# Two attention stages: ScalarE's exponentials ahead of its copies, and in one of them another TensorE order and outputs divided by four

## The chip, the cores and the metric

The kernel runs on one core of a Trainium2 chip. The metric is the device time of one execution in microseconds (us); the median of three runs before the change is 3328.13 us, from 3325.01 to 3331.58. Less is better.

## What is computed

Two transformer blocks run one after the other on 1024 tokens of width 1024, in float32. The change touches two attentions of the second block:

```
# window attention: 8 heads of 64, a band of 128 keys back, one sink per head
logits = where(valid, q @ k.T * 64**-0.5 + bias, -1e30)
m = maximum(max(logits), sink)
p = exp(logits - m);  denom = sum(p) + exp(sink - m)
out = (p / denom) @ v

# sparse attention: 8 heads of 64, up to 256 selected keys of those before each token
score = sum over index heads of iw * relu(iq @ ik.T);  keys kept = top 256 of score
logits = where(kept and causal, (q @ w_uk) . c_kv * 64**-0.5 + bias, -1e30)
out = softmax(logits) @ c_kv @ w_uv
```

## The kernel before

The program is a row of stages, each a block with one instruction list per engine; a stage begins when the one before has ended on all engines. Inside a block the order of an engine's list is the order in which it works, and semaphores hold an instruction until what it needs is there. The function `unrolled(n, stages)` (L1678) writes such a list: in round m it emits, for each pair (lag, step) in the order given, step(m - lag). The change edits these pairs.

**Window attention** (`window_attention`, L2195). A unit u is half a head, four tiles of 128 queries, so there are 16 units. A unit passes these steps:
- `scores(u)` on TensorE (PE, L2298): queries times keys, in a high and a low part, into one of two pairs of PSUM banks;
- `logits(u)` on VectorE (DVE): scale and bias (L2413), a share of another stage's tie-breaking (`tie`, `pick`: among them the scan at L2388), the maximum (L2419), the shift (L2422);
- `weights(u)` on ScalarE (ACT): four exponentials (L2336), the exponential of the sinks (L2339); in even units the rounding of the next head's queries (`round_q`, L2330), in units 6, 10 and 14 a mask (L2348);
- `turn_p(u)` on TensorE: 7 or 8 transposes (L2308) into the only set of PSUM banks for them;
- `copy_turned(u)` on ScalarE (L2355): from there to SBUF;
- `values(u)` on TensorE (L2319), and `output(u)` on VectorE (L2432 to L2438), which divides four tiles at once.

TensorE's round is scores(m), turn_p(m - 1), values(m - 2). Two waits in turn_p matter:

```
pe.wait_ge(p_done, QT * (u + 1))   # the exponentials of unit u
reached(pe, pT_done, u)            # copies 0 .. u - 1: the banks are free
```

**Sparse attention** (`sparse_attention`, L2940). A step works on one tile of 128 queries; tile i (0 to 7) of a head has i + 1 blocks of 128 keys, and there are 64 tiles n. The steps have the same names: `scores` (L3044), `logits` (L3135, the addition of the bias at L3139, the maximum at L3142; a correction of the bias once a head, L3131), `weights` (L3094), `turn_p` (L3057), `copy_turned` (L3107), `values` (L3068), `output` (reciprocal L3147, division L3151, one tile at a time). The transposed weights have one set of PSUM banks here, too, the scores have two, and the weights three buffers. TensorE also makes the next head's keys behind the scores of tiles 0 and 3 (L3022). ScalarE copies them behind the exponentials of tiles 1 and 3 (`copy_keys`, L3082), and behind those of tile 3 it also splits the next head's keys and rounds its queries (`split_head`, L3087, L3089); GpSimd then subtracts twice (L3011, L3015) to get the low parts. The scores of tile 5 wait for the second copy of keys.

## Time and profile before

| what | us |
|---|---|
| median of the runs | 3328.13 |
| time of the profiled execution | 3328.47 |
| its span in the trace | 3326.8 |
| window attention, first transposes to last (from 1904.6 us) | 91.4 |
| sparse attention, first scores to last products (2024 to 2196 us) | 172 |

In the trace, times are counted from the start of the span. PE is TensorE's matrix work, DVE VectorE, ACT ScalarE, POOL GpSimd. A line of a timeline has the start, the duration, the engine, the line of the program, the operation with what it writes and reads, and in brackets how long the engine stood idle before it and what ended that. Several like instructions stand in one line with a count; where an engine pipelines, their durations overlap, and the next start tells when it was free.

### The profile page before, as it was taken

The numbers are of one execution on the slowest core, as the hardware profiler recorded it, in microseconds if no ns is written. First come the engines' busy times: TensorE is split into PE (matmuls) and PEld (weight loads), VectorE is DVE, ScalarE is ACT, GpSimd is POOL, SyncE is SP. The second block draws the span as 40 slices with busy tenths as digits, with TensorE's granted clock in tenths as the row PEclk, the third lists the DMA queues.
The fourth block names the chain that finished last, engine by engine and source line by source line (L and its number), as shares of the span: only waits on it lengthen the run. The fifth ranks groups of instructions, "written<-read, shape, count | busy, mean of one in ns | idle before, by whom it ended". The sixth has DMA issues, their size and how long they took to land. (4 is left out here: it accounts for less than half of the span.)

```text
span 3326.8 us, 40637 instructions
## 1 busy us (share of the span) xinstructions
PE 2959.2 (89%) x15957; PEld 2530.1 (76%) x15957; DVE 1848.2 (56%) x2924; ACT 1027.7 (31%) x1466; POOL 908.3 (27%) x304
## 2 busy tenths in 40 slices
PE   4969998799999999979677577989999899999996
PEld 3869897787888888867566576889779688888885
DVE  7627765555555455562588776864335533333336
ACT  5414543232221222231456354633222211111111
POOL 1213331112333233340123412221121233333333
PEclk9989998799999999989788778999999999999998
DMA  6733323411111111101223322230101111111111
GB/s 231 266 90 71 75 70 131 159 35 49 51 38 63 38 50 38 63 26 62 70 79 123 91 59 61 54 113 25 57 20 70 64 41 48 50 50 50 50 50 51
DMA packets 112339, 240.06 MB, mean 72 GB/s; under 512 B 53524, under 2 KB 72471, under 8 KB 99015
## 3 DMA queue, kind: packets, MB, share of 16 engines
q1 hardware_dynamic: 107175, 220.70, 20.5%
q10 hardware_dynamic: 4320, 14.29, 1.3%
q0 software_dynamic: 704, 3.15, 0.3%
q8 instruction: 95, 1.56, 0.2%
q14 instruction: 45, 0.37, 0.0%
HBM read 202.58 MB, written 38.67 MB: 73 GB/s over the span
## 5 line engine op out<-in xcount | busy, mean ns | idle before, releaser
L1019 PE MATMUL psum<-h_hi,w_hl 128*128 128x512 f32 x2432 | 759.1, 394 | 16.6 <-DVE ffn_relu L1596 12.8
L1008 POOL TENSOR_TENSOR w_hl<-w_raw,w_hl 128x2048 fp32r<-128x2048 f32 x65 | 324.3, 4989 | 877.2 <-ACT w_hl L1002 877.2
L1019 PEld LDWEIGHTS psum<-h_hi,w_hl 128*128 128x128 f32 x2432 | 457.9, 189 | 118.2 <-issue 18.4
L1036 PE MATMUL psum<-w_hl,ffn_a_hi 128*128 128x512 f32 x1600 | 498.1, 392 | 6.3 <-DVE residual L1359 6.3
L1019 PE MATMUL psum<-h_lo,w_hl 128*128 128x512 f32 x1216 | 476.5, 392 | 0.0
L449 PE MATMUL psum<-w_hl,h_hi 128*128 128x256 f32 (+1 forms) x1920 | 353.4, 287 | 29.0 <-POOL w_hl L412 14.6
L1036 PEld LDWEIGHTS psum<-w_hl,ffn_a_hi 128*128 128x128 f32 x1600 | 301.2, 188 | 73.6 <-DVE residual L1359 6.8
L1002 ACT ACTIVATE w_hl<-w_raw 128x2048 fp32r<-128x2048 f32 x65 | 124.5, 1915 | 695.3 <-PE psum L1036 357.9
L412 POOL TENSOR_TENSOR w_hl<-w_raw,w_hl 128x2048 fp32r<-128x2048 f32 (+1 forms) x39 | 184.0, 4718 | 547.7 <-ACT w_hl L404 547.7
L449 PEld LDWEIGHTS psum<-w_hl,h_hi 128*128 128x128 f32 x1920 | 305.5, 196 | 30.9 <-issue 15.6
L1036 PE MATMUL psum<-w_hl,ffn_a_lo 128*128 128x512 f32 x800 | 313.8, 392 | 0.0
L449 PE MATMUL psum<-h_hi,w_hl 128*128 128x512 f32 (+1 forms) x864 | 256.6, 382 | 37.8 <-POOL h_lo L2845 18.0
L1359 DVE TENSOR_TENSOR residual<-residual,psum 128x512 f32<-128x512 f32 x176 | 120.3, 687 | 289.0 <-PE psum L1036 288.9
L449 PE MATMUL psum<-w_hl,h_lo 128*128 128x256 f32 (+1 forms) x960 | 274.6, 286 | 0.0
L1019 PEld LDWEIGHTS psum<-h_lo,w_hl 128*128 128x128 f32 x1216 | 229.3, 189 | 50.8
L1605 DVE TENSOR_TENSOR residual<-residual,psum 128x512 f32<-128x512 f32 x256 | 172.6, 685 | 132.3 <-PE psum L1036 132.3
L449 PEld LDWEIGHTS psum<-h_hi,w_hl 128*128 128x128 f32 x864 | 161.7, 194 | 68.8 <-POOL h_lo L2845 18.5
L1596 DVE TENSOR_SCALAR ffn_relu<-psum,ffn_b_up 128x512 f32<-128x512 f32 x64 | 46.5, 749 | 285.3 <-POOL ffn_a_lo L1570 158.2
L449 PEld LDWEIGHTS psum<-w_hl,h_lo 128*128 128x128 f32 x960 | 187.9, 196 | 0.0
L1346 DVE SCALAR_TENSOR_TENSOR ffn_u<-ffn_raw,ffn_conv,ffn_u 128x1024 f32<-128x1024 f32 x88 | 181.0, 2117 | 0.0
L1036 PEld LDWEIGHTS psum<-w_hl,ffn_a_lo 128*128 128x128 f32 x800 | 150.5, 188 | 33.5
L449 PE MATMUL psum<-h_lo,w_hl 128*128 128x512 f32 (+1 forms) x432 | 164.4, 380 | 0.0
(375 smaller groups left out, 5078.4 us busy)
## 6 DMA issues: line engine op xcount, KB each, us to landing
w_raw<-in_w_up SPq DMA_DIRECT2D x38, 1024.0 KB, 4.8
w_raw<-in_w_down SPq DMA_DIRECT2D x27, 1024.0 KB, 4.9
ada_w<-in_w_ada ACTq DMA_DIRECT2D x26, 512.0 KB, 4.5
w_raw<-in_w_in_T SPq DMA_DIRECT2D x12, 1024.0 KB, 6.8
ada_w<-in_w_ada SPq DMA_DIRECT2D x22, 512.0 KB, 5.0
w_raw<-in_xa_wkv SPq DMA_DIRECT2D x8, 1024.0 KB, 5.2
w_raw<-in_w_in_G SPq DMA_DIRECT2D x8, 648.0 KB, 5.6
p1G<-sb_stage SPq DMA_DIRECT2D x16, 324.0 KB, 3.5
```

What stands on the lines that cost most here:

```text
L412: pool.tensor_tensor(self.k.w_lo[s][:, 0:n], self.k.w_raw[s][:, 0:n], self.k.w_hi[s][:, 0:n].bitcast(F), ALU.subtract)\
L449: mm = pe.matmul(out, lhs, rhs, start=t == 0 and p == 0, stop=t == KT - 1 and p == 2)
L1002: act.activation(self.k.w_hi[s][:, :], self.k.w_raw[s][:, :], ACT.Copy)\
L1008: pool.tensor_tensor(self.k.w_lo[s][:, :], self.k.w_raw[s][:, :], self.k.w_hi[s][:, :].bitcast(F), ALU.subtract).then_inc(self.k.wsem["w_r ...
L1019: m = pe.matmul(k.bank[b][:, :], w[:, t * CW + f * P:t * CW + (f + 1) * P], h[:, t, half * 512:half * 512 + 512], start=t == 0 and w is w_ ...
L1036: m = pe.matmul(k.bank[4 + out % 4][:, :], a[f][:, tile * P:(tile + 1) * P], w[:, f * D + half * 512:f * D + half * 512 + 512], start=f == ...
L1346: dve.scalar_tensor_tensor(out=u[s][:, v, :], in0=raw[s][:, v, j:j + S], scalar=co, in1=u[s][:, v, :], op0=ALU.mult, op1=ALU.add)\
L1359: dve.tensor_tensor(k.x[:, tile, cols], k.x[:, tile, cols], k.bank[4 + o % 4][:, :], ALU.add)\
L1596: dve.tensor_scalar(r[:, b % 2, (b // 2) * 512:(b // 2) * 512 + 512], k.bank[b][:, :], bu[:, ds(2 * g + b % 2, 1)], 0.0, ALU.add, ALU.max) ...
L1605: dve.tensor_tensor(xt, xt, k.bank[4 + o % 4][:, :], ALU.add).then_inc(dn_out, 1)
```

## The change

In the window attention, a round of ScalarE's list now has the exponentials of unit m first, and behind them the copy of unit m - 1. In the sparse attention ScalarE's round has the exponentials of tile m - 1 and then the copy of tile m - 2; TensorE's round has scores(m), turn_p(m - 2), values(m - 3), where it had the transposes first; and four tiles' products go side by side into one PSUM bank, with one reciprocal of four columns and one multiplication of 4 x 64 columns for them.

```
 (window attention, scalar)
-                unrolled(U, [(1, copy_turned), (0, weights)])
+                unrolled(U, [(0, weights), (1, copy_turned)])
 (sparse attention)
-        st = {n: k.sb(c, "dsa_" + n, [P, N]) for n in ("shift", "rden")}
+        st = {"shift": k.sb(c, "dsa_shift", [P, N])}
+        rdens = k.sb(c, "dsa_rden", [P, N // 4, 4])
-        vs = lambda n, lo, hi: k.bank[6 + n % 2][:, lo:hi]
+        FOUR, WIDTH = 4, HD + 1
+        fours = lambda m: k.bank[6 + m % 2][:, 0:FOUR * WIDTH].rearrange("p (j d) -> p j d", d=WIDTH)
-                    sp.wait_ge(out, NT * (h + 1))
+                    sp.wait_ge(out, NT // FOUR * (h + 1))
 (values, tensor)
-                    reached(pe, out, n - 1)
+                    if n % FOUR == 0:
+                        reached(pe, out, n // FOUR - 1)
-                        mm = pe.matmul(vs(n, 0, HD + 1), pT_[n % 2][:, b, :], vv[:, b, h, :],
+                        mm = pe.matmul(fours(n // FOUR)[:, n % FOUR, :], pT_[n % 2][:, b, :], vv[:, b, h, :],
-                unrolled(N, [(2, turn_p), (0, scores), (3, values)])
+                unrolled(N, [(0, scores), (2, turn_p), (3, values)])
 (scalar)
-                unrolled(N, [(2, copy_turned), (1, weights)])
+                unrolled(N, [(1, weights), (2, copy_turned)])
 (output, vector)
-                    h, i = n // NT, n % NT
+                    m, h, i = n // FOUR, n // NT, n % NT
+                    if n % FOUR < FOUR - 1:
+                        return
                     dve.wait_ge(pv, n + 1)
-                    dve.reciprocal(col("rden", n), vs(n, HD, HD + 1)).then_inc(rden, 1)
-                    dve.wait_ge(rden, n + 1)
-                    if i == 0:
+                    dve.reciprocal(rdens[:, m, :], fours(m)[:, :, HD]).then_inc(rden, 1)
+                    dve.wait_ge(rden, m + 1)
+                    if i == FOUR - 1:
                         reached(dve, stored[h % 2], 16 * (h // 2))
-                    dve.tensor_scalar(o[h % 2][:, i, :], vs(n, 0, HD), col("rden", n), None, ALU.mult)\
-                       .then_inc(out, 1)
+                    dve.tensor_tensor(o[h % 2][:, i - FOUR + 1:i + 1, :], fours(m)[:, :, 0:HD],
+                                      rdens[:, m, :].rearrange("p (j a) -> p j a", a=1).broadcast_to([P, FOUR, HD]),
+                                      ALU.mult).then_inc(out, 1)
```

ScalarE in the window attention, units 4 and 5, before (swa_p the exponentials, swa_esink the sinks, q_split the rounded queries, swa_pT the copy):

```order
L2336 ACTIVATE swa_p<-swa_p,swa_shift 128x128
L2336 ACTIVATE swa_p<-swa_p,swa_shift 128x256 x3
L2339 ACTIVATE swa_esink<-swa_sinkd 128x4
L2330 ACTIVATE swa_q_split<-swa_q 128x1024
L2355 ACTIVATE swa_pT<-psum 128x896
L2336 ACTIVATE swa_p<-swa_p,swa_shift 128x256 x4
```

The copy of 896 columns is that of unit 4 itself; the copy of unit 3 stands ahead of the first row. The same place now:

```order
L2336 ACTIVATE swa_p<-swa_p,swa_shift 128x128
L2336 ACTIVATE swa_p<-swa_p,swa_shift 128x256 x3
L2339 ACTIVATE swa_esink<-swa_sinkd 128x4
L2330 ACTIVATE swa_q_split<-swa_q 128x1024
L2355 ACTIVATE swa_pT<-psum 128x1024
L2336 ACTIVATE swa_p<-swa_p,swa_shift 128x256 x4
```

Behind unit 4's exponentials and the rounded queries there is now the copy of unit 3 (1024 columns).

ScalarE in the sparse attention, tiles 3 and 4 of a head, before (dsa_p the exponentials, dsa_k, dsa_k_hi and dsa_q_split the next head's keys and queries, dsa_pT the copy):

```order
L3107 ACTIVATE dsa_pT<-psum 128x384
L3094 ACTIVATE dsa_p<-dsa_p,dsa_shift 128x512
L3082 ACTIVATE dsa_k<-psum 128x512
L3087 ACTIVATE dsa_k_hi<-dsa_k 128x1024
L3089 ACTIVATE dsa_q_split<-dsa_q 128x1024
L3107 ACTIVATE dsa_pT<-psum 128x512
L3094 ACTIVATE dsa_p<-dsa_p,dsa_shift 128x640
```

and now:

```order
L3097 ACTIVATE dsa_p<-dsa_p,dsa_shift 128x512
L3085 ACTIVATE dsa_k<-psum 128x512
L3090 ACTIVATE dsa_k_hi<-dsa_k 128x1024
L3092 ACTIVATE dsa_q_split<-dsa_q 128x1024
L3110 ACTIVATE dsa_pT<-psum 128x384
L3097 ACTIVATE dsa_p<-dsa_p,dsa_shift 128x640
```

The copy of tile 2 (384 columns) has moved from ahead of tile 3's exponentials to behind the whole preparation.

TensorE at the same tiles (dsa_q_split with dsa_k_hi and dsa_k_lo are scores, ident the transposes, dsa_v the values), before:

```order
L3068 MATMUL psum<-dsa_v,dsa_pT 128x65
L3057 MATMUL psum<-ident,dsa_p 128x128 x3
L3044 MATMUL psum<-dsa_k_hi,dsa_q_split 128x512
L3044 MATMUL psum<-dsa_k_lo_1_14834,dsa_q_split 128x512
L3044 MATMUL psum<-dsa_k_hi,dsa_q_split 128x128
L3044 MATMUL psum<-dsa_k_lo_1_14834,dsa_q_split 128x128
L3068 MATMUL psum<-dsa_v,dsa_pT 128x65 x2
L3057 MATMUL psum<-ident,dsa_p 128x128 x4
```

and now:

```order
L3071 MATMUL psum<-dsa_v,dsa_pT 128x65
L3046 MATMUL psum<-dsa_k_hi,dsa_q_split 128x512
L3046 MATMUL psum<-dsa_k_lo_1_14834,dsa_q_split 128x512
L3046 MATMUL psum<-dsa_k_hi,dsa_q_split 128x128
L3046 MATMUL psum<-dsa_k_lo_1_14834,dsa_q_split 128x128
L3059 MATMUL psum<-ident,dsa_p 128x128 x3
L3071 MATMUL psum<-dsa_v,dsa_pT 128x65 x2
```

The scores of tile 4 (512 and 128 columns) stood behind the transposes of tile 2 and now stand ahead of them.

## Rows read from the trace of the kernel before

**Rows 1.** Busy time by stretch: PE, PEld, DVE, ACT, POOL, clock, DMA share, GB/s

```profile
1904.60:1996.00 91.40, 70.32 (x436) 68.14 (x437) 68.84 (x138) 50.60 (x105) 15.35 (x7) 0.74 0.24 54
...
2100.00:2104.00 4.00, 4.00 (x20) 3.82 (x19) 3.69 (x8) 1.72 (x3) 1.63 (x1) 0.60 0.00 0
2127.00:2148.00 21.00, 18.79 (x138) 16.51 (x136) 18.99 (x41) 13.82 (x20) 4.73 (x2) 1.00 0.18 46
```

**Rows 2.** PE's waits in the window attention: us in total, times, longest

```profile
PE psum L2308 <- ACT swa_p L2336: 29.4, 10, 12.6
```

**Rows 3.** Timeline of PE, window attention: transposes and values

```profile
1929.09 1.76 PE L2308 MATMUL psum<-ident,swa_p 128*128 128x128 f32 x7 [1.73 <-ACT swa_p L2336]
1930.64 3.51 PE L2319 MATMUL psum<-swa_v,swa_pT 128*128 128x65 f32 x16
```

**Rows 4.** Timeline of DVE, window attention: first logits of unit 6, a scan

```profile
1936.00 1.22 DVE L2413 SCALAR_TENSOR_TENSOR swa_p<-psum,swa_band 128x128 f32<-128x128 f32 x3 [0.91 <-PE psum L2298]
...
1969.41 3.65 DVE L2388 TENSOR_TENSOR_SCAN swa_rank<-swa_hit 128x1024 f32<-128x1024 bf16 x1 [1.41 <-ACT index_score L2348]
```

**Rows 5.** Timeline of DVE, sparse attention: starts of heads, logits of tiles

```profile
2085.80 0.34 DVE L3131 TENSOR_SCALAR dsa_band<-dsa_band,dsa_far 128x256 f32<-128x256 f32 x1
...
2107.80 0.34 DVE L3131 TENSOR_SCALAR dsa_band<-dsa_band,dsa_far 128x256 f32<-128x256 f32 x1
...
2125.68 1.21 DVE L3135 SCALAR_TENSOR_TENSOR dsa_p<-psum,index_score 128x1024 f32<-128x1024 f32 x1
...
2128.92 0.34 DVE L3131 TENSOR_SCALAR dsa_band<-dsa_band,dsa_far 128x256 f32<-128x256 f32 x1
...
2135.61 0.69 DVE L3135 SCALAR_TENSOR_TENSOR dsa_p<-psum,index_score 128x512 f32<-128x512 f32 x1 [0.20 <-PE psum L3044]
```

**Rows 6.** Timeline of PE, sparse attention, one head

```profile
2129.85 1.09 PE L3057 MATMUL psum<-ident,dsa_p 128*128 128x128 f32 x8
2130.70 0.36 PE L3044 MATMUL psum<-dsa_k_hi,dsa_q_split 128*128 128x256 f32 x1
...
2132.99 1.89 PE L3068 MATMUL psum<-dsa_v,dsa_pT 128*128 128x65 f32 x16
...
2134.86 0.48 PE L3044 MATMUL psum<-dsa_k_hi,dsa_q_split 128*128 128x512 f32 x1
...
2142.01 0.77 PE L3057 MATMUL psum<-ident,dsa_p 128*128 128x128 f32 x5 [1.60 <-ACT dsa_p L3094]
...
2143.42 1.00 PE L3068 MATMUL psum<-dsa_v,dsa_pT 128*128 128x65 f32 x8
```

**Rows 7.** Timeline of ACT, sparse attention: exponentials of tiles 7 and 3, next copy

```profile
2128.64 1.15 ACT L3094 ACTIVATE dsa_p<-dsa_p,dsa_shift 128x1024 f32<-128x1024 f32 x1 [0.20 <-DVE dsa_shift L3142]
...
2137.51 0.72 ACT L3094 ACTIVATE dsa_p<-dsa_p,dsa_shift 128x512 f32<-128x512 f32 x1
...
2140.66 0.58 ACT L3107 ACTIVATE dsa_pT<-psum 128x512 f32<-128x512 f32 x1
```

**Rows 8.** Timeline of ACT, window attention: copy of unit 0, exponentials of unit 4

```profile
1908.08 0.92 ACT L2355 ACTIVATE swa_pT<-psum 128x896 f32<-128x896 f32 x1 [1.75 <-PE psum L2308]
...
1927.44 1.60 ACT L2336 ACTIVATE swa_p<-swa_p,swa_shift 128x128 f32<-128x128 f32 x4 [1.54 <-DVE swa_shift L2422]
...
1929.04 1.04 ACT L2330 ACTIVATE swa_q_split<-swa_q 128x1024 fp32r<-128x1024 f32 x1
```

**Rows 9.** DVE's groups by shape: busy us, mean ns, idle before; both stages

```profile
L3151 DVE TENSOR_SCALAR dsa_o<-psum,dsa_rden 128x64 f32<-128x64 f32 x63 | 17.9, 284 | 2.2
L3147 DVE RECIPROCAL dsa_rden<-psum 128x1 f32<-128x1 f32 x63 | 10.1, 160 | 5.2 <-PE psum L3068 4.3
...
L2438 DVE TENSOR_TENSOR swa_o<-psum,swa_rden 128x256 f32<-128x256 f32 x16 | 6.8, 424 | 0.6
```

**Rows 10.** The bias addition's line: durations min/median/max in ns

```profile
L3139 DVE TENSOR_TENSOR dsa_p<-dsa_p,dsa_band x64: 291/425/1324, 2025.7 to 2189.4; 128x256 f32<-128x256 f32 x56, 128x128 f32<-128x128 f32 x8
```

**Rows 11.** Timeline of POOL, sparse attention: second subtraction of a head

```profile
2142.39 2.38 POOL L3015 TENSOR_TENSOR dsa_q_split<-dsa_q,dsa_q_split 64x1024 fp32r<-64x1024 f32 x1
```

## The prediction

> **What bounds the kernel now.** The change touches two stages out of some forty, so I read the trace by stage: first the table of stretches, then the waits inside the two stages, then their timelines engine by engine. All stages run one after the other, so what a stage gains or loses is gained or lost in the whole.
>
> In the window attention (91.40 us between its first transposes and its last) no engine is full: TensorE is busy 70.32 us at a mean granted clock of 0.74, VectorE 68.84 us [rows 1]. A loop bounds it. The list of waits shows TensorE standing 29.4 us before its transposes, in 10 places, until ScalarE's exponentials are done, 12.6 us of it at the start [rows 2]. What hangs on such a wait is seen at unit 4 (half a head is a unit): the transposes at 1929.09 start as the exponentials end, the products with the values come next at 1930.64, then the scores of unit 6 [rows 3], and VectorE's first operation on those stands 0.91 us at 1936.00 until they are there [rows 4]. So exponentials, transposes, values, scores two units on, logits, and exponentials again form a loop over two units.
>
> In the sparse attention VectorE and TensorE are both nearly full: 18.99 and 18.79 us of 21 [rows 1]; a head's period, from one correction of the bias to the next, is 2128.92 - 2107.80 = 21.12 us [rows 5]. TensorE waits 1.60 us in each head for the exponentials of tile 4 [rows 6], because these stand on ScalarE behind the preparation of the next head's keys and queries: 2140.66 - 2137.51 = 3.15 us from the exponentials of tile 3 to the next copy [rows 7].
>
> **The change, part by part.**
>
> *Window attention, ScalarE's order.* There is one set of PSUM banks for transposed weights, so the transposes of unit u need both the exponentials of u and the copy of unit u - 1. Before, the copy was done while ScalarE waited for the shift of u, so the transposes followed the exponentials at once. Now the copy of u - 1 stands behind the exponentials, and behind what is queued with them: the small exponential of the sinks and, in even units, the rounding of the next head's queries, 1.04 us [rows 8]. The transposes start later by one copy (0.92 us) plus starts, 1.05 us as I take it, and by 2.1 us in an even unit. What it gives: unit 1's exponentials no longer wait behind the copy of unit 0, which waited 1.75 us for the transposes [rows 8]; followed through the timeline this moves VectorE's logits from unit 3 on ahead by 1.1 us.
>
> Does the delay lie on the path? I followed the ten places. At units 4, 7, 9, 11, 13 and 15 TensorE stood waiting and VectorE then waited for what came of it (unit 4: [rows 3, 4]; unit 15 is followed by nothing but the stage's end). Together 2.1 + 5 x 1.05 = 7.35 us. At unit 11 about 1.05 us is taken up, since the scan at 1969.41 waits 1.41 us for a mask in any case [rows 4]. At units 3 and 14 VectorE is busy long enough to hide it. Sum: 7.35 - 1.05 - 1.1 = **+5.2 us**. From below, were all of it hidden, only the gain would stay, -1.1 us. From above, with all nine waits behind the first on the path (two of them, 4 and 14, at 2.1 and seven at 1.05), 11.6 - 1.1 = +10.5 us. I take the value of the walk, between the two.
>
> *Sparse attention, four outputs at once.* A tile's reciprocal and division take 160 and 284 ns; 64 of these pairs are 28.4 us of VectorE. A division of four tiles is as large as the window attention's, 424 ns, so with a reciprocal of at least 160 ns 16 pairs cost 9.4 us [rows 9]: 19 us less on VectorE, 2.4 us a head. If VectorE alone set the pace, that would be the gain. It does not: the next part shows another loop that is as long.
>
> *Sparse attention, the two orders.* On ScalarE the copy of tile n - 1 now stands behind the exponentials of tile n, for tile 3 also behind the whole preparation of the next head. The transposes of tile 3 need the copy of tile 2 (one set of PSUM banks here, too), and this copy starts 3.15 us behind the exponentials of tile 3. On TensorE the scores go first, so nothing else is left for it there: it has done the scores of tiles 4 and 5 and waits. The loop over one head, term by term:
> - scores of tile 3 (2134.86) until VectorE reads them (2135.61): 0.75 [rows 5, 6]
> - logits of tile 3, until its exponentials at 2137.51: 1.90 [rows 5, 7]
> - exponentials of tile 3 and the preparation, until the next copy: 3.15 [rows 7]
> - copy of tile 2: 0.55 (a copy of 512 columns takes 0.58, this one is of 384; and a start) [rows 7]
> - transposes of tile 3, values of tile 2, scores of tile 6: 2.22. Of it 2143.42 - 2142.01 = 1.41 is five transposes and those scores, less 0.1 for four, and 0.2 until the result can be read; six of sixteen value products are 0.71 of 1.89 [rows 6]
> - logits of tile 6: 2.66, which is tile 7's 2.96 less an eighth of 1.21 in two passes [rows 5, 7]
> - division of four tiles: 0.58 [rows 9]
> - logits of tile 7, 2125.68 to 2128.64: 2.96 [rows 5, 7]
> - exponentials of tile 7: 1.15 [rows 7]; copy of tile 6, 896 columns: 0.92 [rows 8]
> - transposes of tile 7, values of 6, scores of 2, transposes of 0, values of 7, until the scores of the next tile 3: 2134.86 - 2129.85 = 5.01, less scores of tile 1 (0.36) and two transposes (0.2), which stand elsewhere now: 4.45 [rows 6]
>
> The sum is 21.29 us against 21.12, so +0.17 us a head, **+1.2 us** over seven heads. VectorE's gain is lost in it: it only waits more. First and last head I take as nothing (the last has no next head to prepare, but its last four outputs come at once). From below: TensorE's waits go altogether, 21.12 down to some 19 us of its work, eight times, -17 us. From above: the 2.5 us of preparation behind the exponentials come on top of the period in seven heads, +17 us. The loop stands nearer the middle than either end.
>
> *The granted clock.* By the loop the transposes of tile 3 start 0.75 + 1.90 + 3.15 + 0.55 = 6.35 us behind the scores of tile 3. Before, TensorE worked from those scores (2134.86) to its wait, 2142.01 - 1.60 = 2140.41, for 5.55 us; of this the transposes of tile 3 and the values of tile 2, about 1.2 us, now come behind the wait. So it waits some 2 us there, in one piece or two, instead of 1.60 [rows 6]. Before, one of the steady heads lost its clock behind such a wait: the mean granted clock was 0.60 from 2100 to 2104 us, so part of it at the lower of the two levels (1.2 and 2.4 GHz) [rows 1], and this head's period was 2107.80 - 2085.80 = 22.00 us [rows 5], 0.88 more than the next. I take three more such heads: **+2.6 us**; bounds 0 and 7 x 0.88 = +6.2.
>
> Sum: 5.2 + 1.2 + 2.6 = +9.0 us on the profiled execution's 3328.47, so 3337.5 us; the median of the runs shown is 0.34 lower, which changes nothing here. A measurement of this kernel can tell about 0.2% from no change, 6.7 us.
>
> **The rivals.**
> - *VectorE's saving lands.* If the loop above is looser than I make it (the preparation overlapping what I put behind it), sparse periods fall towards TensorE's own 19 to 20 us, 1.5 us a head: -12 us, with the window's +5.2, 3321.7 us. For it: VectorE is the fullest engine, 18.99 of 21. Against: TensorE has 18.79, and the copy of tile 2 cannot pass the preparation on ScalarE. It decides for faster if the transposes of tile 3 start 1.5 us or more ahead of where the loop has them. Chance 0.17.
> - *The clock falls in the window attention.* Sixteen value products took 3.51 us at 1930.64 and 1.89 us in the sparse stage at full clock [rows 3, 6]. TensorE now waits longer in most units; if four more units run at the lower level, with 1.6 us for values and about as much for scores and transposes, that is +12 us, 3349 us. Against: the work is the same and the stage's clock was 0.74 already. Chance 0.13.
> - *The window delays are hidden.* VectorE then sets the stage's pace, -1.1 us, and the sum is 3331 us. For it: 68.84 of 91.40 us busy. Against: the 0.91 us waits. Chance 0.12.
> - *A second addition is held.* VectorE's additions of the bias took 425 ns in the median and 1324 ns at most [rows 10]; the long one of each head runs while GpSimd subtracts. GpSimd's second subtraction lasts from 2142.39 on 2.38 us [rows 11], to 7.26 us behind the exponentials of tile 3 at 2137.51; by the loop, tile 6's addition starts 3.15 + 0.55 + 2.22 and one pass over 896 columns (about 1.1) behind them, at 7.0. If GpSimd is later or the addition earlier, up to 0.9 us a head is lost there, +6.3 us, 3344 us. The Trainium skill (SBUF — State Buffer, Who interferes with whom) says that a VectorE instruction with two SBUF inputs and a GpSimd instruction that reads SBUF shut each other out. By that rule the addition would be held whenever they meet; the 1324 ns agree. Chance 0.08.
>
> **How the numbers follow.** The forecast keeps 0.50. Its own spread, by the bounds, is 3331 to 3343 us; a fifth of it lies under the 0.2% line. Slower by over 0.2%: 0.40 of the forecast, the clock's 0.13, most of the held addition: 0.58. Faster: a little over half of the first rival, 0.10. Within 0.2%: the rest, 0.32. The range from 3323 to 3347 leaves out the outer half of the first two rivals.
>
> **What would show it.** In the window attention: ScalarE's copies directly behind the exponentials, transposes 1 to 2 us behind them, and a stage longer by some 5 us. In the sparse one: VectorE's busy time 19 us less, but a period still near 21.3 us, and TensorE's largest wait before the transposes of tile 3, for the copy and not for the exponentials. A period under 20.5 us proves the loop wrong; a window stage no longer than before proves the first part wrong.

## The result, and the profile after

The changed kernel takes 3344.43 us (median of 4 runs, 3340.57 to 3348.03); the kernel before, run beside it, 3326.82 us. The ratio is 1.0049, 95% interval 1.0037 to 1.0062: slower by 0.5%, which is 16 us by the ratio (the two medians lie 17.6 us apart). The forecast was 3337.5 us with a range up to 3347, so the side and the range were right and the size 7 us short; the longest of the four runs lies above the range. The profiled execution took 3340.57 us, the fastest of the four; its span is 3338.9 us, 12.1 longer than before. From its first logits to the start of its last output the window attention grew from 110.2 to 119.1 us (+8.9, forecast +5.2), and the sparse one, to the end of its last output, from 172.0 to 177.6 us (+5.6, forecast +3.8 with the clock); the stretches outside them are 2.4 us shorter. The 3.9 us by which the median lies above the profiled execution are in no trace.

**Window attention.** The stretch from 1.7 us ahead of the first transposes to 1.4 us behind the start of the last, with the columns of [rows 1]; first before, with the same edges, then after. (The 91.40 us from 1904.6 us, which the table and the prediction count from the first transposes, begin with the first exponentials; the first transposes start at 1906.28.)

```profile
1904.58:1997.16 92.58, 71.48 (x447) 69.30 (x448) 68.84 (x138) 50.88 (x106) 15.37 (x7) 0.74 0.24 56
```

```profile
1903.41:2003.61 100.20, 77.33 (x441) 75.23 (x442) 70.36 (x138) 49.33 (x105) 16.55 (x7) 0.70 0.21 49
```

TensorE's waits before the transposes, as in [rows 2]:

```profile
PE psum L2308 <- ACT swa_pT L2355: 21.2, 9, 3.4
...
PE psum L2308 <- ACT swa_p L2336: 12.4, 1, 12.4
```

Behind the first unit all waits are now for a copy and none for exponentials. Without the first one they come to 21.2 us against 29.4 - 12.6 = 16.8 before. But the stretch is 7.6 us longer, and TensorE stands idle for only 1.8 us more of it (100.20 - 77.33 = 22.87, before 92.58 - 71.48 = 21.10): the other 5.9 us are TensorE's own work, which takes longer at a mean granted clock of 0.70 in place of 0.74 (1.0 is the upper of the clock's two levels).

Unit 4 on ScalarE and then on TensorE, to be set beside [rows 3, 8]:

```profile
1925.69 1.60 ACT L2336 ACTIVATE swa_p<-swa_p,swa_shift 128x128 f32<-128x128 f32 x4 [4.76 <-DVE swa_shift L2422]
...
1927.29 1.04 ACT L2330 ACTIVATE swa_q_split<-swa_q 128x1024 fp32r<-128x1024 f32 x1
1928.23 1.00 ACT L2355 ACTIVATE swa_pT<-psum 128x1024 f32<-128x1024 f32 x1
```

```profile
1929.38 0.96 PE L2308 MATMUL psum<-ident,swa_p 128*128 128x128 f32 x7 [3.34 <-ACT swa_pT L2355]
1930.18 2.97 PE L2319 MATMUL psum<-swa_v,swa_pT 128*128 128x65 f32 x16
```

The copy of unit 3 stands behind the exponentials of unit 4 and the rounded queries, as foreseen, and the transposes start 2.1 us behind the rounding's start. The seven transposes run at the full level (0.96 us; 1.76 in [rows 3]), the sixteen value products behind them take 2.97 us, between the 1.89 us of full clock [rows 6] and the 3.51 us of [rows 3]. In units 6, 10 and 14 the mask, too, stands in front of the copy; here that of unit 6, behind the rounding:

```profile
1941.05 1.03 ACT L2348 ACTIVATE index_score<-swa_rank,swa_minus 128x896 f32<-128x896 f32 x1
```

So the transposes start 2.1 us behind the end of the exponentials in units 2, 4, 8 and 12, 3.3 and 2.9 us behind it in units 6 and 10, and 2.2 us in unit 14, which has a mask and no rounding. The long wait comes back in most even units: the transposes of units 2, 4, 6 and 8 start at 1915.60, 1929.38, 1943.13 and 1956.84, 13.7 us apart. From unit 2 to unit 14 (1998.18) it is 82.6 us; before, 1917.10 to 1991.32, 74.2.

**Sparse attention.** VectorE's groups in place of [rows 9], and the addition of the bias:

```profile
L3142 DVE TENSOR_TENSOR dsa_p<-dsa_p,dsa_band 128x256 f32<-128x256 f32 x56 | 33.1, 591 | 1.9
...
L3156 DVE TENSOR_TENSOR dsa_o<-psum,dsa_rden 128x256 f32<-128x256 f32 x16 | 6.8, 424 | 0.6
...
L3152 DVE RECIPROCAL dsa_rden<-psum 128x4 f32<-128x4 f32 x16 | 2.8, 178 | 8.2 <-PE psum L3071 8.2
```

Sixteen reciprocals and divisions cost 9.6 us (forecast 9.4, before 28.0), so the saving is there, 18.4 us. One head, from the rows of VectorE, TensorE, ScalarE and GpSimd, beside [rows 5, 6, 7, 11]:

```profile
2116.54 0.34 DVE L3134 TENSOR_SCALAR dsa_band<-dsa_band,dsa_far 128x256 f32<-128x256 f32 x1
...
2121.77 0.56 DVE L3138 SCALAR_TENSOR_TENSOR dsa_p<-psum,index_score 128x384 f32<-128x384 f32 x1 [1.69 <-PE psum L3046]
...
2124.18 0.68 DVE L3138 SCALAR_TENSOR_TENSOR dsa_p<-psum,index_score 128x512 f32<-128x512 f32 x1
...
2128.39 0.96 DVE L3138 SCALAR_TENSOR_TENSOR dsa_p<-psum,index_score 128x768 f32<-128x768 f32 x1 [0.19 <-PE psum L3046]
2129.39 1.71 DVE L3142 TENSOR_TENSOR dsa_p<-dsa_p,dsa_band 128x256 f32<-128x256 f32 x1
...
2132.00 1.09 DVE L3138 SCALAR_TENSOR_TENSOR dsa_p<-psum,index_score 128x896 f32<-128x896 f32 x1
2133.12 0.51 DVE L3142 TENSOR_TENSOR dsa_p<-dsa_p,dsa_band 128x256 f32<-128x256 f32 x1
...
2138.06 0.34 DVE L3134 TENSOR_SCALAR dsa_band<-dsa_band,dsa_far 128x256 f32<-128x256 f32 x1
```

```profile
2123.39 0.48 PE L3046 MATMUL psum<-dsa_k_hi,dsa_q_split 128*128 128x512 f32 x1
...
2127.42 0.47 PE L3046 MATMUL psum<-dsa_k_hi,dsa_q_split 128*128 128x512 f32 x1 [0.65 <-ACT dsa_k L3085]
...
2129.84 0.63 PE L3059 MATMUL psum<-ident,dsa_p 128*128 128x128 f32 x4 [1.48 <-ACT dsa_pT L3110]
...
2140.27 1.06 PE L3059 MATMUL psum<-ident,dsa_p 128*128 128x128 f32 x8 [0.74 <-ACT dsa_pT L3110]
```

```profile
2126.07 0.72 ACT L3097 ACTIVATE dsa_p<-dsa_p,dsa_shift 128x512 f32<-128x512 f32 x1 [0.47 <-DVE dsa_shift L3145]
...
2129.22 0.47 ACT L3110 ACTIVATE dsa_pT<-psum 128x384 f32<-128x384 f32 x1
...
2138.18 1.15 ACT L3097 ACTIVATE dsa_p<-dsa_p,dsa_shift 128x1024 f32<-128x1024 f32 x1 [1.65 <-DVE dsa_shift L3145]
2139.23 0.90 ACT L3110 ACTIVATE dsa_pT<-psum 128x896 f32<-128x896 f32 x1
```

```profile
2128.45 2.37 POOL L3013 TENSOR_TENSOR dsa_k_lo<-dsa_k,dsa_k_hi 128x1024 fp32r<-128x1024 f32 x1 [17.53 <-ACT dsa_k_hi L3090]
2130.96 2.39 POOL L3017 TENSOR_TENSOR dsa_q_split<-dsa_q,dsa_q_split 64x1024 fp32r<-64x1024 f32 x1
```

The undisturbed period is 2138.06 - 2116.54 = 21.52 us (forecast 21.29, before 21.12). TensorE waits 1.48 us for the copy of tile 2, which starts 2129.22 - 2126.07 = 3.15 us behind the exponentials of tile 3: the forecast's figure to the hundredth. A second wait of 0.65 us, which the forecast had not priced, stands ahead of the scores of tile 5, until the next head's keys are copied. And the addition of tile 5, begun 0.94 us into GpSimd's first subtraction, lasts 1.71 us and ends 0.28 us behind it. Three of the seven periods are longer (2071.11 to 2094.13, to 2116.54, and 2159.58 to 2182.52: 23.02, 22.41 and 22.94 us), and in parts of those heads the granted clock is below full speed (in the other four it is 1.00), as in these stretches:

```profile
2086.00:2094.00 8.00, 8.00 (x54) 7.02 (x53) 6.33 (x9) 3.51 (x5) 1.89 (x1) 0.89 0.01 1
2107.00:2116.00 9.00, 8.58 (x51) 7.77 (x52) 7.90 (x10) 4.98 (x7) 3.77 (x2) 0.81 0.00 0
2172.00:2182.00 10.00, 8.90 (x58) 8.30 (x58) 8.33 (x11) 5.42 (x8) 4.21 (x2) 0.83 0.31 125
```

### The profile page after: what moved, and what is told of

The parts are those of the page before. It is cut to its first block and busy times, and to the rows that moved or that the text cites. A ratio compares the mean times of both kernels' runs of the same rounds, so it can differ in the third digit from the quotient of the medians.

```text
span 3338.9 us, 40493 instructions
## 1 busy us (share of the span) xinstructions
PE 2965.1 (89%) x15957; PEld 2536.0 (76%) x15957; DVE 1841.4 (55%) x2828; ACT 1025.1 (31%) x1466; POOL 908.5 (27%) x304
## 3 DMA queue, kind: packets, MB, share of 16 engines
q0 software_dynamic: 704, 3.15, 0.3%
## 5 line engine op out<-in xcount | busy, mean ns | idle before, releaser
L1019 PEld LDWEIGHTS psum<-h_hi,w_hl 128*128 128x128 f32 x2432 | 457.9, 189 | 118.3 <-issue 18.4
L449 PEld LDWEIGHTS psum<-h_hi,w_hl 128*128 128x128 f32 x864 | 160.3, 192 | 70.6 <-POOL w_hl L412 18.9
```

Of the source, the lines that this page charges most:

```text
L449: mm = pe.matmul(out, lhs, rhs, start=t == 0 and p == 0, stop=t == KT - 1 and p == 2)
L1019: m = pe.matmul(k.bank[b][:, :], w[:, t * CW + f * P:t * CW + (f + 1) * P], h[:, t, half * 512:half * 512 + 512], start=t == 0 and w is w_ ...
```

## The experiments

The theory to be tested was that of the prediction: the window stage pays for the late copies, and the sparse stage is bound by a loop through the preparation of the next head and the copy of tile 2, so VectorE's 2.4 us a head have nowhere to go. Periods below are of a head with undisturbed clock, where the run has one, from VectorE's rows; the first, shorter one of the seven periods is left out. Ratios are to the kernel before, beside each run.

**Apart: the window order, and the fours.** First the change with the window attention's old order, then the fours alone:

```
 win_old (after)
-                unrolled(U, [(0, weights), (1, copy_turned)])
+                unrolled(U, [(1, copy_turned), (0, weights)])
 fours_only (win_old, and)
-                unrolled(N, [(0, scores), (2, turn_p), (3, values)])
+                unrolled(N, [(2, turn_p), (0, scores), (3, values)])
-                unrolled(N, [(1, weights), (2, copy_turned)])
+                unrolled(N, [(2, copy_turned), (1, weights)])
```

> The changed kernel with ScalarE's order in the window attention put back (copies ahead of exponentials there); the sparse attention stays as changed. My theory (the window's copies stand behind the exponentials and delay the transposes): the window stage goes back to 91.4 us from its first transposes to its last (the changed kernel has 100), its scores stop waiting, and the kernel stands 5 to 7 us above the kernel before, all of it in the sparse stage (172 us before, 178 now). Rival (the window stage is only slower because TensorE's clock happened to fall): the stage stays at 97 us or more and the kernel near 3340 us.

Measured: 3335.17 us, ratio 1.0025 (1.0014 to 1.0035). The window stage is back at 110.4 us, the sparse one as in the changed kernel. So half of the loss, 0.24% or 8 us (give or take 5 by the two intervals), is the window order. The rest, 0.25% or 8 us, is a little above the 5 to 7 us that were expected.

> The kernel before with one part of the change alone: four tiles' outputs divided at once; all orders as before. Theory (in the changed kernel VectorE's saving is lost to the loop over ScalarE's preparation of the next head): here the saving of about 2 us of VectorE a head can land as far as TensorE allows, a head's period falls from 21.1 to 20.3 to 20.8 us, and the kernel is 2 to 6 us faster than before. Rival A (the division by fours is itself what costs, since values and outputs wait for whole groups): a period of 21.1 us or more, kernel no faster or slower. Rival B (VectorE alone sets the pace): a period of 19 us, 15 us faster.

Measured: 3324.37 us, ratio 0.9999 (0.9988 to 1.0010), period 21.08 us. That expectation failed: with the old orders, too, VectorE's 18 us buy nothing. The view of what waits for what (2060 to 2180 us), and TensorE's busy time over two undisturbed heads, tell why:

```profile
ACT dsa_pT L3110 <- PE psum L3059: 41.7, 41, 2.3
...
PE psum L3059 <- ACT dsa_p L3097: 11.3, 14, 1.6
...
ACT dsa_p L3097 <- DVE dsa_shift L3145: 2.1, 7, 0.4
```

```profile
2102.00:2145.00 43.00, 38.69 (x279) 33.85 (x277) 36.48 (x60) 28.14 (x41) 9.47 (x4) 1.00 0.18 45
```

In the old order ScalarE and TensorE take turns: a copy waits for its transposes (41.7 us), the exponentials stand behind the copy, and the next transposes wait for them. VectorE's shift is waited for only 2.1 us. TensorE's own work is 38.69 of the 43.00 us, and its waits for exponentials, 11.3 us in some 5.7 heads, are most of the rest. In the kernel before the same waits are 40.9, 11.6 and 2.9 us: it was not VectorE's, full as it looked in [rows 1]. By its figures this run also fits the expectation's rival A, that dividing by fours itself costs what it saves; before_short below, which relieves VectorE in another way, tells against that.

**One order each.** The change with the old window order, and in the sparse attention one of the two orders old:

```
 pe_new_act_old
-                unrolled(N, [(1, weights), (2, copy_turned)])
+                unrolled(N, [(2, copy_turned), (1, weights)])
 pe_old_act_new
-                unrolled(N, [(0, scores), (2, turn_p), (3, values)])
+                unrolled(N, [(2, turn_p), (0, scores), (3, values)])
```

> Window as before; in the sparse attention the division by fours and TensorE's new order (scores first), but ScalarE's old order (copy ahead of exponentials). Theory (it is ScalarE's order, the copy of tile 2 behind the preparation, that makes the loop): TensorE's waits before the transposes of tile 3 go, a period of 20 to 20.8 us, kernel 3 to 8 us faster than before. Rival (it is TensorE's new order that leaves it without work in front of the transposes): a period of 21.3 us or more as in the changed kernel, and the kernel 2 to 6 us slower than before.

Measured: 3329.71 us, ratio 1.0010 (1.0000 to 1.0020), period 21.70 us. The expectation failed and the period is the rival's: TensorE's order alone is no better than the old one. The scores of tile 5 wait for the key copy, 4.1 us in three heads.

> The changed kernel with the old window order and, in the sparse attention, TensorE's old order (transposes ahead of scores) beside ScalarE's new one. Theory (the loop goes through ScalarE's copy of tile 2, which stands behind exponentials and preparation, and TensorE's scores of tile 4 now stand behind the transposes of tile 2, which wait for the copy of tile 1): worse than the changed sparse stage, 22 to 23.5 us a head, 8 to 15 us slower than before in all. Rival (TensorE's new order is what costs): a period at or under 21.3 us, no slower than before.

Measured: 3363.78 us, ratio 1.0104 (1.0083 to 1.0124), periods 24.7 to 25.6 us. The direction was right and the size expected far too small. No head keeps its clock here (0.93 in the shorter ones, 0.87 in the longer), so a part of these periods is TensorE's slower work. TensorE's row of tile 3, and VectorE's of tile 5, show the step I had left out:

```profile
2116.50 1.09 PE L3059 MATMUL psum<-ident,dsa_p 128*128 128x128 f32 x4 [3.27 <-ACT dsa_pT L3110]
```

```profile
2118.90 0.96 DVE L3138 SCALAR_TENSOR_TENSOR dsa_p<-psum,index_score 128x768 f32<-128x768 f32 x1 [3.94 <-PE psum L3046]
```

The scores of tile 5 stand behind the transposes of tile 3, which wait for the copy behind the preparation, and so VectorE's next logits wait as well. With ScalarE's new order TensorE's new order is needed; together they cost 0.25%, ScalarE's alone 1%.

**The window stage.** The kernel before with the new window order, and the rounding behind the copy (the mask stays ahead of it):

```
 round_behind (before)
-                    if u % 2 == 0 and 2 <= u // 2 + 1 < H:
-                        round_q(u // 2 + 1)
                     ... (the mask of units 6, 10 and 14 stays here)
+                def late_round(u):
+                    if u % 2 == 0 and 2 <= u // 2 + 1 < H:
+                        round_q(u // 2 + 1)
...
-                unrolled(U, [(1, copy_turned), (0, weights)])
+                unrolled(U, [(0, weights), (1, copy_turned), (0, late_round)])
```

> The kernel before with the window attention's new order alone, but the rounding of the next head's queries behind the copy of the unit before, not ahead of it. Theory (the window stage is longer since transposes wait for a copy that stands behind the exponentials, and in even units behind the rounding as well): the waits of 2.7 to 3.4 us in even units lose the 1.04 us of the rounding, and of the stage's +8.9 us 4 to 7 us go: 112 to 115 us from the first logits to the last output, against 110.2 and 119.1; the whole is 2 to 5 us slower than before. Rival (the stage lost its clock, and the waits only follow): the stage stays within 2 us of 119 us. Rival (the scores of the next head wait for GpSimd's subtraction, which now starts later): the stage stays at 117 us or more with TensorE waiting for POOL.

Measured: 3328.82 us, ratio 1.0007 (0.9997 to 1.0018); the stage takes 111.0 us. Of 8.9 us, 8.1 are gone, more than expected, with one 1.04-us instruction in six units moved by one place. Its stretch, with the same edges as above, and its waits:

```profile
1905.68:1997.30 91.62, 69.51 (x441) 66.94 (x442) 69.36 (x138) 49.24 (x105) 15.60 (x7) 0.78 0.23 54
```

```profile
PE psum L2308 <- ACT swa_pT L2357: 18.9, 10, 4.7
```

The waits are hardly fewer in sum (18.9 us against 21.2), but TensorE's work is 7.8 us shorter than in the changed kernel (69.51 against 77.33) at a clock of 0.78 against 0.70. In units 4, 6 and 8 the wait before the transposes is none, 1.84 and 1.97 us, where it was 3.34, 3.44 and 3.00; one long one is left, 4.7 us in unit 11. So the lost clock is the larger part of the price, and it goes when those waits are cut; the rival that had the clock fall by itself expected 119 us. The second rival fails as well: TensorE's scores wait 1.4 us for GpSimd's subtractions in this stage, in three places, where it was 2.6 us before.

**The sparse loop: what has to move.** If the preparation is what delays the copy of tile 2, moving it behind the copy should help (prep_behind); and taking it apart should help more (spread: second key copy ahead of the exponentials of tile 3, the split behind the copy of tile 2, the rounding one round on; key_ahead: the rounding directly behind the split). All three with the old window order:

```
 prep_behind (win_old; prepare has the lines on copy_keys and split_head out of weights)
-                unrolled(N, [(1, weights), (2, copy_turned)])
+                unrolled(N, [(1, weights), (2, copy_turned), (1, prepare)])
 spread (win_old; in key_ahead round_queries stands under n % NT == 3, behind split_keys)
-                unrolled(N, [(1, weights), (2, copy_turned)])
+                unrolled(N, [(1, early), (1, weights), (2, copy_turned), (1, later)])
+                def early(n):
 ...
+                    if n % NT == 3 and h < H:
+                        copy_keys(h, 1)
+                def later(n):
 ...
+                    if n % NT == 1 and h < H:
+                        copy_keys(h, 0)
+                    if n % NT == 3 and h < H:
+                        split_keys(h)
+                    if n % NT == 4 and h < H:
+                        round_queries(h)
```

> Window as before; the sparse attention as changed, except that ScalarE's copy of the next head's keys and the splitting of keys and queries stand behind the copy of the tile before, not between the exponentials and that copy. Theory (the loop runs through the preparation): the term of 3.15 us becomes about 0.7, TensorE is left with its own work of some 19 us, a period of 19.3 to 20.5 us, kernel 5 to 12 us faster than before, and TensorE keeps its clock in all heads. Rival (the loop is elsewhere, in the lower clock or in the order of scores and transposes): a period still above 21 us, kernel not faster than before.

Measured: 3333.15 us, ratio 1.0023 (1.0012 to 1.0034), period 21.90 us in each of six heads, at full clock (the first, shorter head has 0.91). The expectation failed. TensorE and VectorE:

```profile
2123.40 0.47 PE L3046 MATMUL psum<-dsa_k_hi,dsa_q_split 128*128 128x512 f32 x1 [1.02 <-ACT dsa_k L3085]
```

```profile
2124.38 0.96 DVE L3140 SCALAR_TENSOR_TENSOR dsa_p<-psum,index_score 128x768 f32<-128x768 f32 x1 [0.58 <-PE psum L3046]
2125.37 1.71 DVE L3144 TENSOR_TENSOR dsa_p<-dsa_p,dsa_band 128x256 f32<-128x256 f32 x1
```

There is a second loop of the same length: key copy, scores of tile 5 (now 1.02 us late), logits of tile 5 with the held addition, logits of 6 and 7, exponentials of 7, and by copy, transposes, scores, logits and exponentials of tile 3 round to the next key copy. Putting the key copy behind the copy of tile 2 lengthened it by 0.4 us. In the changed kernel both end almost together: the logits of tile 6 start at 2132.00 without a wait, and changed_short below, without the held addition, has a period only 0.08 us shorter.

> The changed kernel with the old window order, and in the sparse attention its division by fours and its orders, but the preparation taken apart: the second copy of keys ahead of the exponentials of tile 3, where ScalarE waits for the shift, the split of the keys behind the copy of tile 2, the rounding of the queries behind the copy of tile 3. Theory (two loops set the changed period, one by the copy of tile 2 behind the preparation, one by the scores of tile 5 that wait for the second copy of keys): both are cut by 1 us and more, the period falls from 21.5 us to 19.5 to 20.8 us a head, VectorE's saving begins to land, and the kernel is 3 to 12 us faster than before. Rival (VectorE's additions held by GpSimd, or TensorE's own 19 us with its lost clock, set the period whatever ScalarE's order is): 21 us or more, no faster than before.

Measured: 3326.17 us, ratio 1.0001 (0.9991 to 1.0011), period 21.26 us in each of the six heads behind the first, at full clock. The expectation failed; the figure is the rival's.

> As the run with the preparation taken apart, but the rounding of the queries stays directly behind the split of the keys, ahead of the copy of tile 3: only the second copy of keys and the copy of tile 2 come earlier. Theory: the two loops are cut all the same, since the scores of tile 5 no longer wait for the keys; the copy of tile 3 comes 2 us later than with the rounding one round on, so the period lies between that run's and 21.5 us, some 20 to 21.2 us. Rival (GpSimd's hold): what counts is when GpSimd's subtractions run, which is the same as in the changed kernel give or take 1 us, so 21 us or more.

Measured: 3328.99 us, ratio 1.0007 (0.9995 to 1.0018), period 21.26 us: the rival's again, so what is left does not hang on the rounding. The wait for the keys is gone in both. VectorE's rows of spread:

```profile
2107.61 0.56 DVE L3150 SCALAR_TENSOR_TENSOR dsa_p<-psum,index_score 128x384 f32<-128x384 f32 x1 [2.72 <-PE psum L3046]
...
2114.94 1.75 DVE L3154 TENSOR_TENSOR dsa_p<-dsa_p,dsa_band 128x256 f32<-128x256 f32 x1
```

```profile
2114.03 2.38 POOL L3013 TENSOR_TENSOR dsa_k_lo<-dsa_k,dsa_k_hi 128x1024 fp32r<-128x1024 f32 x1 [16.37 <-ACT dsa_k_hi L3090]
```

From 2107.61 to the shift of tile 7 VectorE works almost without a stop, one addition held for 1.75 us in place of 0.42; then it waits 2.72 us until exponentials, copy, transposes and scores have come round.

**GpSimd's hold.** To see what the hold is worth, GpSimd's two subtractions of a head are cut to 64 columns from the second head on, in spread, in the change with the old window order, and in the kernel before. These versions leave out the low parts of keys and queries, so their scores are others; the other engines' instructions keep their number and shapes:

```
 spread_short (spread), changed_short (win_old), before_short (before)
 ... (k_lo and k_few have room of their own; from the second head on k_lo is not written again)
+                    C = 64 if h else S
-                    pool.tensor_tensor(k_lo[s][:, :], kk[s][:, :], k_hi[s][:, :].bitcast(F), ALU.subtract)\
+                    pool.tensor_tensor(k_few[:, :] if h else k_lo[0][:, :], kk[s][:, 0:C], k_hi[s][:, 0:C].bitcast(F), ALU.subtract)\
-                    pool.tensor_tensor(q_split[s][HD:P, :], q[s][HD:P, :], q_split[s][HD:P, :].bitcast(F),
+                    pool.tensor_tensor(q_split[s][HD:P, 0:C], q[s][HD:P, 0:C], q_split[s][HD:P, 0:C].bitcast(F),
```

> The run with the preparation taken apart, but from the second head on GpSimd's two subtractions of a head are of 64 columns (the low parts of keys and queries are left out, so the scores are others; the instructions on all other engines are the same). It removes the hold and nothing else. Theory: no addition of VectorE is over 0.6 us, period 19.9 to 20.1 us, 8 to 10 us faster than the run with the preparation apart. Rival (GpSimd only fills time that VectorE would wait anyway): period 21.0 us or more.

Measured: 3316.08 us, ratio 0.9967 (0.9956 to 0.9979), period 19.86 us, close to the theory's 19.9 to 20.1; the longest addition is 0.43 us. Two starts of heads:

```profile
2108.71 0.34 DVE L3148 TENSOR_SCALAR dsa_band<-dsa_band,dsa_far 128x256 f32<-128x256 f32 x1
...
2128.57 0.34 DVE L3148 TENSOR_SCALAR dsa_band<-dsa_band,dsa_far 128x256 f32<-128x256 f32 x1
```

> The changed kernel with the old window order, and from the second head on GpSimd's two subtractions of a head of 64 columns (the low parts of keys and queries left out). Theory (in the changed kernel two loops of about 21.5 us run, and the held addition lies on the one through the key copy and the scores of tile 5, while the copy of tile 2 behind the preparation bounds the other): the period falls little, to 21.0 to 21.4 us, 0 to 3 us. Rival (the hold alone is what takes VectorE's saving): the period falls by 1.2 us or more, to 20.3 or under.

Measured: 3331.64 us, ratio 1.0012 (1.0001 to 1.0024), period 21.43 us, 0.08 less than with the hold:

```profile
2114.46 0.35 DVE L3136 TENSOR_SCALAR dsa_band<-dsa_band,dsa_far 128x256 f32<-128x256 f32 x1
...
2135.90 0.34 DVE L3136 TENSOR_SCALAR dsa_band<-dsa_band,dsa_far 128x256 f32<-128x256 f32 x1
```

In the changed kernel the hold is covered by the loop through the copy of tile 2, even a little more than expected. The same three heads lose clock (23.04, 22.39 and 22.77 us), so the hold is not the cause of that either.

> The kernel before, and from the second head of the sparse attention on GpSimd's two subtractions of a head of 64 columns (the low parts of keys and queries left out). Theory (before, exponentials and transposes take turns on ScalarE and TensorE, and VectorE's work is not on the path, which is why dividing by fours gave nothing with the old orders): no addition over 0.6 us any more, but a period within 0.3 us of 21.1, and no more than 2 us faster. Rival (VectorE with its held addition sets the pace before as well): a period of 20.2 or under, 6 to 9 us faster.

Measured: 3324.30 us, ratio 0.9995 (0.9984 to 1.0005), period 20.94 us, as the theory had it: of the 0.9 us a head that the addition gets shorter, 0.18 us arrive. The kernel before has little use for a faster VectorE.

```profile
2124.26 0.34 DVE L3133 TENSOR_SCALAR dsa_band<-dsa_band,dsa_far 128x256 f32<-128x256 f32 x1
...
2145.19 0.34 DVE L3133 TENSOR_SCALAR dsa_band<-dsa_band,dsa_far 128x256 f32<-128x256 f32 x1
```

**All of the work, with the hold avoided.** In spread, keys rounded and subtracted in halves, and GpSimd's work started behind VectorE's additions:

```
 timed (spread; GpSimd)
-                    pool.wait_ge(k_rounded, h + 1)
+                    for half in range(2):
+                        pool.wait_ge(k_rounded, 2 * h + half + 1)
+                        if h:
+                            pool.wait_ge(biased, NT * (h - 1) + (3, 5)[half])
...
+                    if h:
+                        pool.wait_ge(biased, NT * (h - 1) + 7)
```

> The run with the preparation taken apart, and GpSimd's subtractions between VectorE's additions of the bias: keys rounded and subtracted in two halves of 512 columns, the first half once the addition of tile 2 is done, the second behind that of tile 4, the queries' subtraction behind that of tile 6. All work is done. Theory (with the preparation apart the loop is VectorE's work from the logits of tile 2 to the shift of tile 7, 16.15 us, plus exponentials, copy, transposes and scores back to tile 2, 5.1 us, and it holds one addition of 1.75 us in place of 0.42): the addition goes back to 0.42 to 0.6, the period falls from 21.26 by 1.0 to 1.3 us to 19.9 to 20.3, and the kernel is 7 to 10 us faster than the run with the preparation apart, so 0.2 to 0.3% faster than before. Rival (TensorE, at 18.8 us of work a head, sets the period with its waits): 21.0 us or more, the same as before.

Measured: 3320.84 us, ratio 0.9979 (0.9970 to 0.9988), period 19.87 us in every head behind the first. Two starts of heads on VectorE, its additions, and GpSimd's work:

```profile
2077.50 0.34 DVE L3154 TENSOR_SCALAR dsa_band<-dsa_band,dsa_far 128x256 f32<-128x256 f32 x1
...
2097.37 0.34 DVE L3154 TENSOR_SCALAR dsa_band<-dsa_band,dsa_far 128x256 f32<-128x256 f32 x1
```

```profile
L3162 DVE TENSOR_TENSOR dsa_p<-dsa_p,dsa_band 128x256 f32<-128x256 f32 x56 | 24.8, 443 | 1.9
```

```profile
2068.86 1.28 POOL L3017 TENSOR_TENSOR dsa_k_lo<-dsa_k,dsa_k_hi 128x512 fp32r<-128x512 f32 x1 [3.05 <-ACT dsa_k_hi L3096]
2073.24 2.36 POOL L3023 TENSOR_TENSOR dsa_q_split<-dsa_q,dsa_q_split 64x1024 fp32r<-64x1024 f32 x1 [3.10 <-DVE dsa_p L3162]
```

The additions' mean is 443 ns (591 in the changed kernel), and GpSimd's second subtraction, 2.36 us, fits between two of them. This version beats both kernels: the change's division by fours pays once the preparation and the hold are out of the loop. (No run has this preparation with tiles divided one at a time, so how much of the gain is the fours' own is not shown.)

## Why the prediction was right, and where not

- **Window, the late copies: right in kind, under-sized.** Forecast +5.2, measured +8.9, and +8 by taking the order back. The failed step is the walk over the ten places of the old trace ("At units 4, 7, 9, 11, 13 and 15"). The new waits are at units 2, 4, 6, 7, 8, 10, 11, 12 and 14: a delay of 2.1 us or more fell in every even unit from 2 on, not in unit 4 alone, and the odd ones mostly don't wait any more. That the mask, too, stands ahead of the copy, about 1 us of it in units 6, 10 and 14, is not in the walk. The upper bound with 2.1 us at two units only was not one for this pattern, though its 10.5 us held.
- **Window, the clock: a rival that came in part.** It was taken as apart from the delays (0.13, +12 us). In fact 5.9 of the 7.6 us are TensorE's longer work, and it went away with the longer waits (round_behind). TensorE stands still for only 1.8 us more, where the walk had +5.2 of delay; that a sum without the clock came within 4 us of the stage's +8.9 is in part luck.
- **Fours: right.** 18.4 us off VectorE's work (forecast 19) and nothing of it in the time. But of the reason given for the kernel before, VectorE and TensorE nearly full, the half on VectorE was wrong: fours_only and before_short show that it had next to nothing to give, and the waits show TensorE's work taking turns with ScalarE's.
- **The sparse loop: right, 21.52 us for 21.29, though the rise is 0.40 us a head where 0.17 was forecast.** From start to start in the rows of after the terms are 0.79, 1.89, 3.15, 0.62, 2.16, 2.67, 0.55, 2.96, 2.09 and 4.63, 21.51 in all. Such starts add up to the period whatever sets it, so what speaks for the loop is that each term agrees; the two that were off are the last (4.63 for 4.45) and the copy of tile 2 (0.62 for 0.55). With the second loop relieved (changed_short) the forecast's own loop has 21.43. What the walk missed is that a second loop, through the key copy and the held addition, is as long; so undoing the first alone (prep_behind) won nothing.
- **The clock in the sparse stage: right in sum, not in count.** Three heads lost clock where one did before, so two more and not three; but they lost 1.50, 0.89 and 1.42 us, which less the 0.88 of before is +2.9 for +2.6. The rest of +5.6 is the period, 0.40 in place of 0.17 a head, +2.4 over six heads, and +0.3 in the first and last head (there are six such periods, where the forecast counted seven). Why these three heads and no others stays open: spread and timed lost none behind the first head, and prep_behind none either; pe_old_act_new lost some in all, fours_only in two, and before_short shows one long period (2102.27 to 2124.26).
- **The rivals.** VectorE's saving does land at 19.9 us a head, in timed, but not in the order that was changed. The second addition (tile 6) is 0.51 us at 2133.12, begun just ahead of the end of GpSimd's second subtraction, and costs 0.1. The first one grew from 1.32 to 1.71 us instead; by changed_short that cost nothing here. It is still the rule that the forecast named from the Trainium skill (SBUF — State Buffer, Who interferes with whom): the addition begun at 2129.39 ended 0.28 us behind GpSimd's subtraction, and with that one cut to 64 columns (changed_short) none was over 0.43 us.

## What to carry to other kernels

A busy engine with short waits need not be the bound: ask who waits for it, and take its work away in one run, before pricing a saving there. When a loop is undone look for the next one of nearly the same length; here three had to go (the copy behind the preparation, the scores behind the key copy, the held addition) before 2.3 us of saved work a head gave 1.25. And in an in-order queue the small instruction between a result and the one that hands it on is worth its place: 1.04 us of rounding in front of a copy, in six of sixteen units, cost 8 us.

## What had not been expected of the hardware

- How long the addition is held depends on when GpSimd starts: 1.32 us before, 1.71 in the changed kernel, 1.75 in spread; in the two shown it ends 0.28 us behind GpSimd's subtraction, and so does the 0.51-us addition at 2133.12 behind the second one (2130.96 + 2.39 = 2133.35). VectorE's scaling and masking pass, which reads PSUM and SBUF, is not held: the one at 2128.39 took 0.96 us over 768 columns, nearly all of it beside GpSimd's subtraction from 2128.45 on; the mean of such passes is 957 ns in the changed kernel and 957 in changed_short, where GpSimd does next to nothing.
- The same matrix work of the window stage took 77.3 us at a mean granted clock of 0.70 and 69.5 us at 0.78, though TensorE's waits before the transposes differ by 2.3 us in sum (21.2 and 18.9). The rows differ in how these waits are cut: six of 2.7 us and more against one.
